# Weight-product steps of `kb` issued between the indexer's tiles, and three selection rounds moved behind the fox attention

## Chip, cores, metric

One core of a Trainium2 chip runs the whole kernel. The metric is the device time of one execution in microseconds (us), as a median over runs.

## What is computed

Two transformer blocks over 512 tokens of width 1024. The change lies in the first one:

```
h = rmsnorm(x); proj = h @ w_in
qa, ka, va, gate_a, qi, ki, wi, qb, kb, vb, fb, gate_b = split(proj)
# branch A: sparse attention. Indexer scores choose 128 keys per query
score[t,s] = sum_h wi[t,h] * relu(qi[t,h] . ki[s])     # 8 index heads of 64
sel = top_k(score, 128); softmax attention of qa over the chosen ka, va
# branch B ("fox"): logits[t,s] = qb.kb/8 + c[t] - c[s],  c = cumsum(log_sigmoid(fb + b))
# then gates, merge, norms, and the second block (two more attentions, a feed-forward layer)
```

## The kernel before, in words

Each engine has an instruction stream written out by hand in program order, and semaphores join them. There is no planner that reorders: what stands first in an engine's stream runs first, and a waiting instruction holds everything behind it.

**Weight products.** Weights come in chunks of up to 128x2048 numbers (`plan_weights`). Chunks 0 to 3 belong to `qi`, 4 to `sm`, 5 and 6 to `qb`, 7 and 8 to `kb`, 9 and 10 to `vb`, 11 and 12 to `qa`. SP's `load(c)` (L487 to L495) fetches a chunk, ScalarE (ACT) makes its rounded high part (`hi_through`, L644), GpSimd (POOL) the remainder (`lo_through`, L570), and TensorE (PE) multiplies: three matmuls of 128x512 for each of 8 row blocks and 4 output tiles, so 32 steps of 3 for a 512 wide unit (`gemm`, `part`, L1438). There are two buffers for each of raw, high and low. `load(c)` waits until chunk c-2 has been split; the high part of c waits until PE has used c-2. The outputs of a unit stand in PSUM banks 0 to 3.

**Order in the stretch of the change.** PE: `qb`; transposes of the indexer's queries (`t.qi`, 8 tiles of 4 transposes, banks 4 to 7 twice) and keys (`t.ki`, 2 tiles); 24 score tiles `idx` (head h, query block 1 to 3, two matmuls each, L1557, banks 4 to 7); `t.ka`; `cum` (the cumulative sum of log f, L1565); `kb`; `vb`; then the fox attention. ACT: it copies `qb` out of PSUM (L655), splits the index keys (`twice_high` on `kdI`, L707), applies relu to the `idx` tiles (L747), splits chunks 8 and 9, copies `cum` out as `cT` (L655), then `kb`, then splits chunk 10 and so on. VectorE (DVE): low halves of `kdI` (L1080), two small scalings (L1139, L1141), copies of `t.qi` and `t.ki` (L1006), the weighted sum of the score tiles into `sc` (L1160, L1163), three causal masks (L1168), a copy of `t.ka`, then `top_rounds(ROUNDS_FIRST)`: each round is three MAX8 (L1178) and three MATCH_REPLACE8 (L1182). Behind them `split_pair(0)` (L1057) rounds the first head pair of `qbT` and `kbT` into `tQ` and `tK`. The other rounds, up to 16 in all, follow the fox attention on DVE, ahead of the mask scaling L1204, the rope of `qa` (L951 to L985) and its low halves `spA` (L1073).

**POOL's order** is a loop at L573 to L579: for `qb` and then `kb`, first the low parts of all chunks up to two beyond the unit's first (8 for `qb`, 10 for `kb`), then four scalings of the unit's tiles by the norm (L579). Then it makes the low halves of pair 0 (L601).

**SP's order**: `load(9)`; then, in the same queue, it waits until `cT` is out of PSUM, stores it to DRAM (L525), waits for that, loads two rows of it spread over all partitions (`cB`, L498), and only then comes `load(10)`. After `load(12)` it waits for pair 0's halves and issues 12 small DMAs that stack two heads into `fQ` and `fK` (`stack_head`, L508 and L509). The fox attention's first matmuls (L1480) wait for the first six.

Of the kernel before, what the change touches and what calls it, by code (L numbers as in the profile page):

```python
# [27 lines left out]
NB = S // P  # L28
# [124 lines left out]
CHUNKS, UNITS = plan_weights()  # L153
# [27 lines left out]
NU = NB * H  # L181

PAIR_HI_AT, PAIR_LO_AT = {1: 1, 5: 2, 13: 3}, {0: 1, 3: 2, 11: 3}
ROUNDS_FIRST = 10
PT_W = NB * (NB + 1)
RING = 5

# [3 lines left out]
def plan_banks():  # L191

    count = [0] * 8
    use = {}

    def fill(stage, banks):
        use[stage] = []
        for b in banks:
            use[stage].append((b, count[b]))
            count[b] += 1  # L200

    four = [0, 1, 2, 3]

    def attention(name):
        a = ATT[name]
        use[name + ".l"], use[name + ".t"], use[name + ".o"] = [], [], []
        for i in range(NU):
            for stage, b in ((".l", (4, 5, 2)[i % 3]), (".t", (6, 7, 3)[i % 3])):
                use[name + stage].append((b, count[b]))
                count[b] += 1  # L210
        for h in range(H):
            use[name + ".o"].append((h % 2, count[h % 2]))
            count[h % 2] += 1

    fill("qi", four); fill("norm1", [6, 7]); fill("sm", four)
    fill("qb", four)
    fill("t.qi", [4, 5, 6, 7] * 2); fill("t.ki", [4, 5])
    fill("idx", [4 + i % 4 for i in range(24)])
    fill("t.ka", [4, 5]); fill("cum", [6])
    fill("kb", four); fill("vb", four)  # L220
    attention("fox")
    fill("qa", four); fill("ga", four); fill("gb", four)
    fill("t.qa", [4, 5, 6, 7] * 2)
    attention("dsa")
    for n in ("ya0", "ya1", "yb0", "yb1", "m0", "m1", "m2", "m3", "wo0", "wo1", "e0"):
        fill(n, four)
    fill("norm2", [6, 7]); fill("e1", four); fill("pg0", four); fill("pg1", four)
    fill("norm3", [6, 7])
    fill("sq", four); fill("norm4", [6, 7]); fill("skv", four)
    fill("ql", four); fill("kvl", four)  # L230
    fill("t.sq", [4, 5, 6, 7] * 2); fill("t.sk", [4, 5, 6, 7])
    fill("t.cq", [4, 5, 6]); fill("t.ck", [7, 4])
    attention("swa")
    fill("uq0", four); fill("ukv0", four); fill("t.mq0", [4, 5, 6, 7])
    fill("uq1", four); fill("t.mk0", [4, 5, 6, 7])
    fill("ukv1", four); fill("t.mq1", [4, 5, 6, 7]); fill("t.mk1", [4, 5, 6, 7])
    attention("mla")
    for n in ("za0", "za1", "zb0", "zb1", "n0", "n1", "n2", "n3", "wp0", "wp1"):
        fill(n, four)
    fill("f0", four); fill("norm5", [6, 7])  # L240
    for i in range(1, DFF // 256):
        fill(f"f{i}", four)
    fill("xr", list(range(8))); fill("down", list(range(8)))
    return use


USE = plan_banks()


def build(nc, dram, out):  # L250
    ctx = ExitStack()
    with ctx:
        def sb(name, shape, dt=F32):
            return ctx.enter_context(nc.sbuf_tensor(name, shape, dt))
# [31 lines left out]
        aH = sb("aH", [P, KD, S], F32R)  # L286
        aL = sb("aL", [P, KD, S], F32R)
# [135 lines left out]
        def wait_filled(eng, stage, i):  # L423
            b, n = USE[stage][i]
            eng.wait_ge(filled[b], n + 1)
# [5 lines left out]
        def bank_of(stage, i):  # L431
            return bank[USE[stage][i][0]]
# [201 lines left out]
        def _(act):  # L634
# [17 lines left out]
            def evac(stage, i, dst, src=None, scale=1.0):  # L652
                wait_filled(act, stage, i)
                src = bank_of(stage, i)[:] if src is None else src
                empties(act.activation(dst, src, ACT.Copy, scale=scale), stage, i)  # L655
# [77 lines left out]
            ahead("qb")  # L733
            for j in range(NB):
                evac("qb", j, qbT[:, j, :])
            act.wait_ge(roped, 3)
            twice_high(kdI[:, 0], sm[:, :, SM_KI:SM_KI + DH])
            wait_filled(act, "t.ki", 1)
# [202 lines left out]
        def _(dve):  # L941
# [243 lines left out]

            top_rounds(ROUNDS_FIRST)

# [14 lines left out]
            softmax("fox", sp, pT, fox_bias)  # L1202
            top_rounds(TOPK // 8 - ROUNDS_FIRST)
            link(dve.tensor_scalar(sc[:], sc[:], TAKEN * 0.9, NEG, ALU.is_gt, ALU.mult))  # L1204
# [182 lines left out]
        def _(pe):  # L1387
# [6 lines left out]
            def fills(ins, stage, i):  # L1394
                ins.then_inc(filled[USE[stage][i][0]], 1)

            def gemm(unit, in_hi, in_lo, token_major, in_ready=None, between=None, k_first=0, by_rows=False):

                first, n_chunks, _, _ = UNITS[unit]
                for c in range(first, first + n_chunks):
                    if c != first + n_chunks - 1 or by_rows:

                        for k in range(CHUNKS[c][0]):
                            if between and CHUNKS[c][3] + k == UNITS[unit][2] - 1:
                                between()
                            for j in range(4):
                                part(unit, c, j, in_hi, in_lo, token_major, in_ready, k_first, k, k + 1)
                    else:  # L1410
                        for j in range(4):
                            part(unit, c, j, in_hi, in_lo, token_major, in_ready, k_first, 0, CHUNKS[c][0])

            def part(unit, c, j, in_hi, in_lo, token_major, in_ready, k_first, k0, k1):

                first, n_chunks, total, n = UNITS[unit]
                if k0 == 0 and j == 0:
                    pe.wait_ge(w_hi_ready, c + 1)
                    pe.wait_ge(w_lo_ready, c + 1)
                if c == first and k0 == 0:  # L1420
                    open_bank(unit, j)
                out_b = bank_of(unit, j)
                wh, wl = w_view(w_hi, c), w_view(w_lo, c)
                for k in range(k0, k1):
                    kk = CHUNKS[c][3] + k
                    if in_ready and j == 0:
                        in_ready(kk)
                    ah, al = in_hi[:, k_first + kk, :], in_lo[:, k_first + kk, :]
                    if token_major:
                        tok = slice(j * P, (j + 1) * P)  # L1430
                        o = out_b[:, 0:n]
                        pairs = ((ah[:, tok], wh[:, k, :]), (ah[:, tok], wl[:, k, :]), (al[:, tok], wh[:, k, :]))
                    else:
                        col = slice(j * P, (j + 1) * P)
                        o = out_b[:, :]
                        pairs = ((wh[:, k, col], ah), (wh[:, k, col], al), (wl[:, k, col], ah))
                    for m, (l, r) in enumerate(pairs):
                        ins = pe.matmul(o, l, r, start=(kk == 0 and m == 0), stop=(kk == total - 1 and m == 2),  # L1438
                                        skip_group_check=True)
                if kk == total - 1:  # L1440
                    fills(ins, unit, j)
                elif j == 3 and k1 == CHUNKS[c][0]:
                    ins.then_inc(w_used, 1)
# [15 lines left out]
            def turn_tile(stage, i, src, rows=P):  # L1459

                o = open_bank(stage, i)
                for b in range(NB):
                    ins = pe.transpose(o[0:rows, b * P:(b + 1) * P], src(b), ident[:])
                fills(ins, stage, i)
# [76 lines left out]
            pe.wait_ge(cst_landed, 32)  # L1541
            pe.wait_ge(half_ready, 1)
            pe.wait_ge(split_lo, NB)
            for j in range(H):
                turn_tile("t.qi", j, lambda b: spI[:, b, j, :].bitcast(F32))
            pe.wait_ge(split_lo, NB + 2)
            for j in range(2):
                turn_tile("t.ki", j, lambda b: kdI[:, j, b, :].bitcast(F32))
            for j in range(H):
                wait_emptied(pe, "t.qi", j)  # L1550
            for j in range(2):
                wait_emptied(pe, "t.ki", j)
            for i in range(24):
                h, b = i // 3, 1 + i % 3
                o = open_bank("idx", i)[:, 0:(b + 1) * P]
                for m in range(2):
                    ins = pe.matmul(o, qiS[:, h, b * P:(b + 1) * P], kiS[:, m, 0:(b + 1) * P], start=m == 0, stop=m == 1)  # L1557
                fills(ins, "idx", i)
            pe.wait_ge(split_lo, NB + 4)
            for j in range(2):  # L1560
                turn_tile("t.ka", j, lambda b: kdI[:, j, b, :].bitcast(F32))
            pe.wait_ge(logf_ready, 1)
            o = open_bank("cum", 0)
            for jb in range(NB):
                ins = pe.matmul(o[0:H, :], lf[:, 3, jb * H:(jb + 1) * H], tab("cum")[:, (3 - jb) * P:(3 - jb) * P + S],  # L1565
                                start=(jb == 0), stop=(jb == NB - 1))
            fills(ins, "cum", 0)
            gemm("kb", aH, aL, False)
            gemm("vb", aH, aL, True)
            attention("fox", stacked(lambda h: fQ[:, h % 2, :], lambda h, m: fK[:, h % 2, m, :]),  # L1570
                      lambda h, kb, m: vbS[:, m, kb, (h // 2) * P:(h // 2 + 1) * P], sp, pT, "vb")
# [140 lines left out]
```

## Time and profile before

| | us |
|---|---|
| Median of 2 runs | 1342.22 (1342.12 to 1342.32) |
| Profiled execution, its own time | 1343.0 |
| Its span, first to last instruction | 1341.2 |
| PE busy in the span | 1242.0 (93%) |
| DVE, ACT, POOL busy | 603.9, 558.0, 549.0 |
| Mean granted PE clock | 0.972 of full speed |

In the rows below, "busy" counts an instruction from its start to its modelled end, and matmuls overlap, so that neighbouring matmuls of 128x512 start 0.23 us apart although each is shown with 0.39. Text in square brackets is idle time of the engine before the row, and what ended it. All times of day are us from the start of the span.

### The profile page before, as it was taken

The numbers are of one execution on the slowest core, as the hardware profiler recorded it, in microseconds if no ns is written. First come the engines' busy times: TensorE is split into PE (matmuls) and PEld (weight loads), VectorE is DVE, ScalarE is ACT, GpSimd is POOL, SyncE is SP. The second block draws the span as 40 slices with busy tenths as digits, with TensorE's granted clock in tenths as the row PEclk, the third lists the DMA queues.
The fourth block names the chain that finished last, engine by engine and source line by source line (L and its number), as shares of the span: only waits on it lengthen the run. The fifth ranks groups of instructions, "written<-read, shape, count | busy, mean of one in ns | idle before, by whom it ended". The sixth has DMA issues, their size and how long they took to land.

```text
span 1341.2 us, 15931 instructions
## 1 busy us (share of the span) xinstructions
PE 1242.0 (93%) x5982; PEld 1032.4 (77%) x5982; DVE 603.9 (45%) x1447; ACT 558.0 (42%) x987; POOL 549.0 (41%) x272
## 2 busy tenths in 40 slices
PE   6989799987999898789797889999999999999997
PEld 4868578876888787679686778887878888888886
DVE  6579686084024517476778830244523131221003
ACT  5442472495333444444683663333432222222112
POOL 4325534553343424323244734434334434343441
PEclk9999699998999999889899999999999999999999
DMA  7203642200422212232002004222323333322221
GB/s 235 77 32 111 162 106 94 63 33 32 172 95 95 94 63 94 95 110 57 32 17 95 1 32 157 94 94 95 95 82 107 94 94 95 95 95 110 94 94 63
DMA packets 71084, 119.20 MB, mean 89 GB/s; under 512 B 5593, under 2 KB 33113, under 8 KB 70625
## 3 DMA queue, kind: packets, MB, share of 16 engines
q1 hardware_dynamic: 71008, 118.19, 27.3%
q8 instruction: 48, 0.79, 0.2%
q14 instruction: 28, 0.22, 0.1%
HBM read 107.67 MB, written 4.21 MB: 83 GB/s over the span
## 4 chain that ended last, share of the span: by engine, by line
PE 76%; DVE 12%; ACT 4%; issue 3%; DMA 2%; POOL 2%; SPq 1%; DVEq 0%; POOLq 0%; ACTq 0%
PE bank L1438 61%; PE bank L1679 9%; PE bank L1511 3%; DVE sc L1182 1%; DVE m L1178 1%; PE bank L1480 1%; PE bank L1493 1%; DVE yB L951 1%; ACT sc L691 1%; DMA fK<-kbT 1%; DVE sp L1020 1%; DVE tmp L1235 1%; DVE sc L1020 1%; DMA w_raw<-in_w_in 1%; SPq L508 1%
## 5 line engine op out<-in xcount | busy, mean ns | idle before, releaser
L570 POOL TENSOR_TENSOR w_lo<-w_raw,w_hi 128x2048 fp32r<-128x2048 f32 (+5 forms) x99 | 430.1, 4345 | 659.9 <-ACT w_hi L644 659.9
L1438 PE MATMUL bank<-aH,w_hi 128*128 128x512 f32 x800 | 312.4, 391 | 5.6 <-DVE aL L1247 3.9
L1438 PE MATMUL bank<-aH,w_lo 128*128 128x512 f32 x800 | 312.0, 390 | 0.0
L1438 PE MATMUL bank<-aL,w_hi 128*128 128x512 f32 x800 | 311.8, 390 | 0.0
L644 ACT ACTIVATE w_hi<-w_raw 128x2048 fp32r<-128x2048 f32 (+5 forms) x99 | 178.1, 1799 | 301.2 <-PE bank L1438 218.8
L1438 PEld LDWEIGHTS bank<-aH,w_hi 128*128 128x128 f32 x800 | 150.6, 188 | 39.3 <-issue 7.5
L1438 PEld LDWEIGHTS bank<-aH,w_lo 128*128 128x128 f32 x800 | 150.5, 188 | 31.5
L1438 PEld LDWEIGHTS bank<-aL,w_hi 128*128 128x128 f32 x800 | 150.6, 188 | 30.9
L1438 PE MATMUL bank<-uH,w_hi 128*128 128x512 f32 x256 | 102.1, 399 | 15.1 <-DVE uL L1222 5.5
L1438 PE MATMUL bank<-w_hi,aH 128*128 128x512 f32 (+4 forms) x256 | 91.7, 358 | 20.4 <-POOL w_lo L570 9.5
L951 DVE TENSOR_TENSOR sg<-bank,rB 128x512 f32<-128x512 f32 x32 | 22.1, 689 | 188.2 <-PE bank L1438 188.0
L1438 PE MATMUL bank<-uL,w_hi 128*128 128x512 f32 x256 | 100.9, 394 | 0.0
L1438 PE MATMUL bank<-uH,w_lo 128*128 128x512 f32 x256 | 100.9, 394 | 0.0
L1438 PE MATMUL bank<-w_lo,aH 128*128 128x512 f32 (+4 forms) x256 | 90.0, 351 | 0.0
L1438 PE MATMUL bank<-w_hi,aL 128*128 128x512 f32 (+4 forms) x256 | 89.7, 350 | 0.0
L951 DVE TENSOR_TENSOR fg<-bank,rB 128x512 f32<-128x512 f32 x22 | 15.1, 691 | 127.2 <-PE bank L1438 127.2
L1438 PEld LDWEIGHTS bank<-w_hi,aH 128*128 128x128 f32 x256 | 49.7, 194 | 29.1 <-issue 20.3
L1438 PEld LDWEIGHTS bank<-uH,w_hi 128*128 128x128 f32 x256 | 48.8, 191 | 28.3 <-issue 11.2
L1679 PE MATMUL bank<-w_hi,fH 128*128 128x512 f32 x176 | 68.5, 389 | 0.8 <-ACT xT L655 0.8
L1679 PE MATMUL bank<-w_lo,fH 128*128 128x512 f32 x176 | 68.5, 389 | 0.0
L1679 PE MATMUL bank<-w_hi,fL 128*128 128x512 f32 x176 | 68.5, 389 | 0.0
L1042 DVE TENSOR_TENSOR pT<-bank,pT 128x256 fp32r<-128x256 f32 (+3 forms) x128 | 58.3, 458 | 5.9 <-ACT pT L685 5.9
(279 smaller groups left out, 1975.5 us busy)
## 6 DMA issues: line engine op xcount, KB each, us to landing
w_raw<-in_w_in SPq DMA_DIRECT2D x24, 1024.0 KB, 5.1
w_raw<-in_w_gate SPq DMA_DIRECT2D x22, 512.0 KB, 3.9
w_raw<-in_w_up SPq DMA_DIRECT2D x22, 512.0 KB, 4.8
w_raw<-in_w_down SPq DMA_DIRECT2D x11, 1024.0 KB, 4.9
w_raw<-in_w_merge SPq DMA_DIRECT2D x8, 1024.0 KB, 4.9
w_raw<-in_w_out SPq DMA_DIRECT2D x8, 1024.0 KB, 5.0
w_raw<-in_w_ple_gate SPq DMA_DIRECT2D x4, 1024.0 KB, 4.9
fK<-kbT SPq DMA_DIRECT2D x24, 128.0 KB, 2.7
```

Of the source, the lines that this page charges most:

```text
L508: sp_.dma_start(dst[0:DH].bitcast(F32), top.bitcast(F32)).then_inc(head_landed[h % 2], 16)
L570: pool.tensor_tensor(out=w_lo[:, c % 2, 0:n], in0=w_raw[:, c % 2, 0:n], in1=w_hi[:, c % 2, 0:n].bitcast(F32), op=ALU.subtract).then_inc(w_ ...
L644: act.activation(w_hi[:, c % 2, 0:n], w_raw[:, c % 2, 0:n], ACT.Copy).then_inc(w_hi_ready, 1)
L691: act.activation(s, s, ACT.Exp, bias=nbias[:, i:i + 1], scale=scale, accum_out=sums[:, i:i + 1]).then_inc(exped, 1)
L951: return dve.tensor_tensor(out=o, in0=a, in1=b, op=ALU.mult)
L1020: empties(dve.tensor_tensor_reduce(out=sc_[:, i % RING, 0:n], in0=bank_of(name + ".l", i)[:, 0:n], in1=k_bias(h, b), scale=1.0, scalar=-3e ...
L1042: empties(dve.tensor_tensor(out=p_views(a, u, pt, 1), in0=t_view(a, u), in1=p_views(a, u, pt, 0).bitcast(F32), op=ALU.subtract), name + ". ...
L1178: ins = dve.max(out=m8[:, b - 1, :], in_=sc[:, lo:hi])
L1182: ins = dve.match_replace(out=sc[:, lo:hi], in_to_replace=m8[:, b - 1, :], in_values=sc[:, lo:hi], imm_value=TAKEN)
L1438: ins = pe.matmul(o, l, r, start=(kk == 0 and m == 0), stop=(kk == total - 1 and m == 2), skip_group_check=True)
L1511: ins = pe.matmul(o[:, cols], values(h, kb, vp), probs, start=(kb == 0 and m == 0), stop=(kb == 2 and m == 2), skip_group_check=True)
L1679: ins = pe.matmul(bank_of("down", i)[:], l[:, kk, tok], r[:, k, col], start=(kk == 0 and m == 0), stop=(kk == NF - 1 and m == 2))
```

## The change

`kb` gets its PSUM banks right behind `qb`. ACT splits chunk 8 right behind its copies of `qb`. The 32 steps of `kb` are issued one at a time: four behind the odd tiles of `t.qi`, two behind the tiles of `t.ki`, 24 behind the score tiles, two behind the tiles of `t.ka`; the `gemm("kb", ...)` goes. Seven rounds stand ahead of fox and nine behind it, where there were ten and six.

```diff
-ROUNDS_FIRST = 10
+ROUNDS_FIRST = 7
@@ plan_banks
-    fill("qb", four)
+    fill("qb", four); fill("kb", four)
     fill("t.qi", [4, 5, 6, 7] * 2); fill("t.ki", [4, 5])
     fill("idx", [4 + i % 4 for i in range(24)])
     fill("t.ka", [4, 5]); fill("cum", [6])
-    fill("kb", four); fill("vb", four)
+    fill("vb", four)
@@ block.scalar
             for j in range(NB):
                 evac("qb", j, qbT[:, j, :])
+            hi_through(UNITS["kb"][0] + 1)
             act.wait_ge(roped, 3)
             twice_high(kdI[:, 0], sm[:, :, SM_KI:SM_KI + DH])
@@ block.tensor
+            kb_at = [0]
+            def kb_step():
+                c, k, j = kb_steps[kb_at[0]]
+                part("kb", c, j, aH, aL, False, None, 0, k, k + 1)
+                kb_at[0] += 1
+            kb_steps = [(c, k, j) for c in (UNITS["kb"][0], UNITS["kb"][0] + 1) for k in range(CHUNKS[c][0])
+                        for j in range(NB)]
             for j in range(H):
                 turn_tile("t.qi", j, lambda b: spI[:, b, j, :].bitcast(F32))
+                if j % 2:
+                    kb_step()
             pe.wait_ge(split_lo, NB + 2)
             for j in range(2):
                 turn_tile("t.ki", j, lambda b: kdI[:, j, b, :].bitcast(F32))
+                kb_step()
...
                 fills(ins, "idx", i)
+                kb_step()
             pe.wait_ge(split_lo, NB + 4)
             for j in range(2):
                 turn_tile("t.ka", j, lambda b: kdI[:, j, b, :].bitcast(F32))
+                kb_step()
...
             fills(ins, "cum", 0)
-            gemm("kb", aH, aL, False)
             gemm("vb", aH, aL, True)
```

## Rows read from the trace of the kernel before

**Rows 1.** Stages by window: busy of PE, PEld, DVE, ACT, POOL; clock; DMA share; GB/s

```profile
73.00:82.00 9.00, 5.66 (x42) 4.35 (x41) 7.50 (x16) 2.54 (x7) 0.00 (x0) 1.00 0.05 17
...
140.30:145.00 4.70, 0.16 (x1) 0.16 (x1) 0.75 (x1) 1.96 (x2) 3.44 (x1) 0.71 0.84 195
```

**Rows 2.** Chain of waits, 60 to 160 us: start, us, what

```profile
75.53 4.88 DVE qiS L1006 x8
...
136.10 0.44 DVE tQ L1057
```

**Rows 3.** PE in order of time: transposes, scores, cum, first product, fox

```profile
76.28 2.45 PE L1463 MATMUL bank<-ident,spI 128*128 128x128 f32 x16 [1.38 <-DVE qiS L1006]
78.76 1.16 PE L1463 MATMUL bank<-ident,kdI 128*128 128x128 f32 x8
81.86 1.41 PE L1557 MATMUL bank<-kiS,qiS 128*128 128x256 f32 x7 [1.93 <-DVE kiS L1006]
...
92.91 3.59 PE L1565 MATMUL bank<-cst,lf 128*8 128x512 f32 x8
...
144.84 0.69 PE L1480 MATMUL bank<-fK,fQ 128*128 128x128 f32 x2 [4.59 <-DMA fK<-kbT]
```

**Rows 4.** Line L1438 between 96 and 141: ns min/median/max, first and last start

```profile
L1438 PE MATMUL bank<-aH,w_hi x32: 389/389/499, 96.4 to 117.6; 128*128 128x512 f32 x32
...
L1438 PE MATMUL bank<-w_hi,aH x32: 389/389/389, 118.3 to 139.4; 128*128 128x512 f32 x32
```

**Rows 5.** ACT in order of time

```profile
73.68 0.71 ACT L707 ACTIVATE kdI<-sm 128x256 fp32r<-128x256 f32 x2
...
109.53 0.57 ACT L655 ACTIVATE cT<-bank 8x512 f32<-8x512 f32 x1
...
119.59 1.92 ACT L644 ACTIVATE w_hi<-w_raw 128x2048 fp32r<-128x2048 f32 x1 [0.47 <-DMA w_raw<-in_w_in]
```

**Rows 6.** POOL in order of time

```profile
95.14 4.73 POOL L570 TENSOR_TENSOR w_lo<-w_raw,w_hi 128x2048 fp32r<-128x2048 f32 x1 [26.18 <-ACT w_hi L644]
99.82 5.19 POOL L579 TENSOR_TENSOR qbT<-qbT,rB 128x512 f32<-128x512 f32 x4
...
126.16 5.06 POOL L579 TENSOR_TENSOR kbT<-kbT,rB 128x512 f32<-128x512 f32 x4
...
211.82 4.62 POOL L570 TENSOR_TENSOR w_lo<-w_raw,w_hi 128x2048 fp32r<-128x2048 f32 x1 [6.01 <-ACT w_hi L644]
```

**Rows 7.** DVE in order of time

```profile
74.43 0.76 DVE L1080 TENSOR_TENSOR kdI<-sm,kdI 128x256 fp32r<-128x256 f32 x2 [10.66 <-ACT kdI L707]
75.11 0.17 DVE L1139 TENSOR_SCALAR sm<-sm 128x32 f32<-128x32 f32 x1
...
95.45 7.16 DVE L1168 TENSOR_TENSOR sc<-sc,cst 128x128 f32<-128x128 f32 x3
102.64 1.29 DVE L1006 CAST kaS<-bank 128x512 fp32r<-128x512 f32 x2
103.85 1.47 DVE L1178 MAX8 m<-sc 128x8 f32<-128x256 f32 x3
...
215.36 1.70 DVE L1204 TENSOR_SCALAR sc<-sc 128x1152 f32<-128x1152 f32 x1
```

**Rows 8.** Windows around an idle time of PE: columns as in rows 1

```profile
23.00:26.00 3.00, 0.34 (x2) 0.00 (x0) 3.00 (x1) 2.98 (x4) 3.00 (x2) 1.00 0.00 0
26.00:29.50 3.50, 3.40 (x8) 2.69 (x9) 3.50 (x2) 0.41 (x1) 3.50 (x1) 0.53 0.65 185
```

**Rows 9.** Weight loads of PE among the score tiles

```profile
83.83 0.99 PEld L1557 LDWEIGHTS bank<-kiS,qiS 128*128 128x128 f32 x6
```

**Rows 10.** SP's queue in order of time

```profile
111.61 0.83 SPq L498 DMA_DIRECT2D cB<-cum_scratch  x2
112.54 14.11 SPq L495 DMA_DIRECT2D w_raw<-in_w_in  x3
```

**Rows 11.** DVE behind the fox attention

```profile
255.88 2.50 DVE L1073 TENSOR_TENSOR spA<-tmA,spA 128x512 fp32r<-128x512 f32 x4 [27.77 <-ACT spA L702]
```

## Prediction, before the changed kernel was run

> **What bounds the kernel now.** I read the page's busy shares first: PE is busy 93% of the span, so only stretches where PE stands are worth anything. The windows of the stretch [rows 1] show two. From 73 to 82 PE is busy for 5.66 of 9.00 us, while it waits for DVE to copy the transposed queries out. From 140.3 to 145.0 it does nothing, and the reader is to see that the DMA share there is 0.84: head stacks are on their way. The chain of waits [rows 2] tells who is late in each: DVE's copies of `qiS` from 75.53, and at the end the pair cast `tQ` at 136.10, directly behind the last selection round on DVE, and then a DMA into `fK` [rows 3]. Fox starts at 144.84 after 4.59 us of idle PE [rows 3], so 8.74 us lie between `tQ` and fox. Behind the rounds the score phase of 24 tiles runs from 81.86 to 92 [rows 3]; the product `kb` fills PE until `vb` starts at 118.3 [rows 4].
>
> So the start of fox is set by the latest of three chains: DVE's rounds (136.10 today), the scaled `kbT` on POOL (126.16 + 5.06 = 131.22 today [rows 6]), and PE's `vb` (140.25 today). The change touches all three. I follow each to its new time.
>
> **1. Chunk 8 goes ahead of the index keys on ACT.** `hi_through` now stands between the last copy of `qb` and the split of `kdI`, which today starts at 73.68 [rows 5]. It costs one L644, 1.92 us [rows 5]; what queues behind it on ACT is `kdI`, and DVE waits for that. `kdI` is split at 76.3 instead of 74.4. Its weights are there: SP fetches them while `qb` runs. POOL starts the low part of chunk 8 at 75.7, runs 4.62 us [rows 6] to 80.3, and then goes on with four scalings of `qbT` of 1.3 us each (5.19 in all [rows 6]) to 85.5. Today all this happens at 95 to 105, behind the scores.
>
> **2. DVE's low halves of `kdI` meet POOL.** At 76.3 DVE has two tensor_tensor of `kdI`, 0.76 us together [rows 7]. The causal masks L1168 show what POOL does to such instructions: three of 128x128 took 7.16 us [rows 7], from 95.45, just behind POOL's start at 95.14, to 102.6: the first ended when POOL's 4.73 us did, the next two each after one more scaling [rows 6, 7]. Put at 76.3: the first ends at 80.4, the second at 81.7. Two small tensor_scalar follow (L1139 and L1141, 0.4 us together undisturbed, the first of them in [rows 7]). Whether they wait too is not shown for their shape. The nearest row is L1204, one tensor_scalar with one SBUF input: it took 1.70 us, and ended 0.6 us after POOL's 4.62 from 211.82 [rows 6, 7]. Bounds: 0.4 us and 2.6 us (two scalings); I take 2.6. The copies of `qiS` then start at 84.4 instead of 75.53, 8.9 later. The copies themselves read PSUM and are not slowed (`kaS` took 1.29 for two beside POOL's scalings [rows 6, 7]).
>
> The Trainium skill, "SBUF — State Buffer", section "Who interferes with whom", says that VectorE and GpSimd share a port pair under an exclusive lock: a VectorE instruction with two SBUF inputs, or a one-input one in a 2-port mode, blocks fully against a GpSimd instruction that reads SBUF. The trace agrees with the first half by 7.16 us for three small masks. By this rule the two small scalings do wait, which gives the 2.6; if only the two-input half held, the result would come out 2.2 lower. The rule also turns the sum: without any lock it would be no gain and no loss, which is a rival below.
>
> **3. PE until the scores.** PE issues `t.qi` 0 to 3 and steps 0 and 1 by 76.2, then stands until DVE has emptied a bank at 85.1. A tile of transposes takes 0.46 (two in 1.16 with its tail, four in 1.91 at 73 [rows 3]), a step (139.4 - 118.3) / 31 = 0.68 [rows 4]. Left are six tiles (2.8) and four steps (2.7): 90.6. But the granted clock falls after such a stand: after the idle time at 23 to 26 it was 0.53 for 3.5 us (the level of 1.2 GHz for nearly all of it, instead of 2.4) [rows 8]. That does half the work of 3.5 us: +1.75. Scores start at 92.4 instead of 81.86. The steps do fill 4 us here, but the stand has grown from 3.3 us to about 9.
>
> **4. Scores with 24 steps between.** One head of three tiles needs 0.99 us of PE (six loads [rows 9]), three steps 2.04; eight heads 24.3, to 116.7. DVE and ACT, which paced this phase at 10 us, now have room. Then two `t.ka` and two steps 2.3, to 119.0; `cum` 3.5 [rows 3], to 122.5. So `kb` is complete at 119.0, where it was complete when `vb` started at 118.3; `vb` could start at 122.5, where it was 118.3. All of what `kb` hides in the scores is spent on the later start, and `cum`, which was at 92.91, now stands behind it.
>
> **5. The late `cum` holds chunk 10.** This is the step that I think decides. SP loads chunk 10 only after `cT` is stored and reloaded [rows 10]. Today `cT` ends at 110.10 and ACT gets chunk 10 at 119.59 (it waited for the DMA for its last 0.47 us [rows 5]): 9.49 us, of which 7.0 from the issue at 112.54 [rows 10]. In the new order ACT has split chunk 9 by 118.6, copies `cT` at 122.6 to 123.2, and gets chunk 10 at 132.7. High 1.92, low 4.62 with 0.1 between: 139.3. POOL scales `kbT` only behind that low part: +5.06 [rows 6] = 144.4. Plus the 8.74 from `tQ` to fox: **153.1**, against 144.84.
>
> **6. The two other chains.** DVE: three masks now come before POOL's next split starts (0.9 instead of 7.16), `kaS` is out at 119.0, a round takes (136.10 - 103.85) / 10 = 3.225 us [rows 2, 7], seven 22.6: 141.6. The three rounds saved are hidden under 144.4. PE: chunk 9's low part ends at 123.3, half of `vb` (16 steps, 10.9) at 134.2, then it stands 5 us for chunk 10 until 139.3, and the other half with 1.75 of low clock ends at 152.0. Both come earlier than 153.1, PE by 1.1 us only. That gap being short, fox may start at the full clock; I give nothing for it, at most 2 us.
>
> **7. Behind fox.** Nine rounds instead of six: 9.7 us more on DVE. DVE stood 27.77 us before `spA` [rows 11], waiting for ACT. 18.1 are left, and the rope, now at about 227 in today's times, no longer needs to meet POOL's split. Cost nothing. If that cover were gone it would be up to 9.7. No DMA moves there, and all weights behind chunk 11 keep their distance from fox.
>
> **Sum.** Fox starts 153.1 - 144.84 = 8.3 us later, and nothing behind it gives that back. On the profiled execution (1343.0, with a span of 1341.2 in it) this makes 1351.3; the median of the runs shown lies 0.8 below the profiled one: **1350.5**. The terms' own range is +4.3 (small scalings unhindered, no low clock) to +11, so 1346.5 to 1353.
>
> **Rivals.**
> - *No lock at 76.* If DVE's halves slip in before POOL (0.6 us decide), copies start at 77.4, scores at 83.8, `cT` ends at 114.6, chunk 10 at 124.1, `kbT` at 135.8, rounds at 133: fox at 144.6. No change, 1342. For it: only that ACT's `kdI` is just 0.6 behind POOL. Against it: the masks, in the same order, 0.3 apart, lost. 0.12.
> - *Faster: the rounds decide, as they do today.* If in addition chunk 10 were not late (landing by 119), fox would follow the rounds: 133.2 + 8.74 = 142.0, 2.8 us earlier, 1339.4. It decides from the point where `cT` to chunk 10 takes under 4 us; the 9.49 of today speaks against it, and that today's chain of waits runs through the rounds speaks for it. 0.09.
> - *Slower: the interleaving itself costs PE.* Each change between a score tile and a step could lose the 0.11 us by which one first matmul of the `kb` product is longer than the rest (0.499 beside 0.389 [rows 4]): 48 changes make 5.3, with everything behind: 1355.8. The rows of steady tiles speak against it. 0.12.
> - *The cover behind fox is gone* (DVE's nine rounds and rope reach `spA`): that takes 18 us of DVE work more than I see, and then costs up to the 9.7 of the three rounds: 1360. 0.03.
>
> The likeliest case holds 0.62, and 0.02 is for what I don't see. Two per cent, 27 us, is about what a measurement of this kernel can tell from no change, and no case comes near it: faster 0.01, same 0.97, slower 0.02. The range takes the no-change case and the dearer interleaving: 1341 to 1357.
>
> **What would show it.** Right: `qiS` copies at about 84 with L1080 stretched to 5 us behind POOL's L570; PE standing some 9 us before its second block of `t.qi`; `cT` at 123; an idle PE of some 5 us in the middle of `vb`, ended by POOL's `w_lo`; rounds done before `kbT` is scaled; fox at 153; DVE still idle for some 18 us before `spA`. Wrong: L1080 at 0.4 us each (step 2), chunk 10 on ACT less than 8 us behind `cT` (step 5), score heads taking more than 3.2 us (step 4), or the chain running through L1182 into `tQ`.

## The result, and the profile after

Slower by 0.7%: the changed kernel has a median of 1353.56 us (1350.24 to 1362.2, 11 runs), the one before, run beside it again, 1344.35 (1342.12 to 1346.81, 10 runs). The ratio is 1.0072, with a 95% interval of 1.0053 to 1.0091; by it 9.7 us were lost, where 8.3 were forecast. As a time, 1350.5 was forecast; of the 3.1 us by which the median lies above it, 2.1 are the kernel before itself, which had 1342.22 over two runs and has 1344.35 over ten. The profiled execution took 1350.58, its span is 1348.8.

That span is only 7.6 over the old one, because this execution came to its first transpose of `t.qi` at 70.70, the one of before at 72.99. The 2.29 us lie ahead of everything the change touches, in the first product, and are an accident of the two profiles: in the nine profiles of this document the first transpose comes between 70.58 and 74.23, whatever the kernel. So from here on stretches are compared from that first transpose, called T0. **F** is the time from T0 to fox's first matmul: 144.84 - 72.99 = 71.85 before [rows 3], 152.40 - 70.70 = 81.70 after.

| us after T0 | before | forecast | after |
|---|---|---|---|
| first copy of `qiS` starts (DVE) | 2.54 | 11.4 | 11.28 |
| first score tile (PE) | 8.87 | 19.4 | 19.28 |
| `cT` out of PSUM (ACT) | 37.11 | 50.2 | 50.95 |
| ACT starts chunk 10 | 46.60 | 59.7 | 60.40 |
| last selection round ahead of fox (DVE) | 63.07 | 68.6 | 69.82 |
| `kbT` scaled (POOL) | 58.23 | 71.4 | 71.87 |
| end of `vb` (PE) | 67.26 | 79.0 | 80.97 |
| F | 71.85 | 80.1 | 81.70 |
| first `qa` matmul, behind fox | 125.39 | | 135.14 |
| end of the span | 1268.2 | | 1278.1 |

The last three rows: 9.85, 9.75 and 9.9 us over before. The whole loss is there when fox starts, and nothing behind it adds or gives back.

The start of the loss is in DVE's timeline of the changed kernel, with POOL's beside it:

```profile
73.94 4.22 DVE L1081 TENSOR_TENSOR kdI<-sm,kdI 128x256 fp32r<-128x256 f32 x1 [12.45 <-ACT kdI L707]
78.09 1.48 DVE L1081 TENSOR_TENSOR kdI<-sm,kdI 128x256 fp32r<-128x256 f32 x1
79.49 1.23 DVE L1140 TENSOR_SCALAR sm<-sm 128x32 f32<-128x32 f32 x1
80.76 1.19 DVE L1142 TENSOR_SCALAR lf<-lf 128x32 f32<-128x32 f32 x1
...
116.05 0.70 DVE L1169 TENSOR_TENSOR sc<-sc,cst 128x128 f32<-128x128 f32 x3
```

```profile
73.38 4.51 POOL L570 TENSOR_TENSOR w_lo<-w_raw,w_hi 128x2048 fp32r<-128x2048 f32 x1 [6.70 <-ACT w_hi L644]
77.84 1.44 POOL L579 TENSOR_TENSOR qbT<-qbT,rB 128x512 f32<-128x512 f32 x1
79.25 1.44 POOL L579 TENSOR_TENSOR qbT<-qbT,rB 128x512 f32<-128x512 f32 x1
80.65 1.26 POOL L579 TENSOR_TENSOR qbT<-qbT,rB 128x512 f32<-128x512 f32 x1
```

The two low halves of `kdI` took 5.62 instead of 0.76 [rows 7], the two small scalings 1.23 and 1.19 instead of 0.17 and 0.18: four instructions in a row, each of which ends within 0.3 us after one of POOL's. The masks, 7.16 before, took 0.70, since POOL was idle beside them. The trace agrees with the rule of the Trainium skill that the prediction weighed ("SBUF — State Buffer", "Who interferes with whom"), and the small scalings, with one SBUF input each, waited too. For such an instruction the rule asks for a 2-port mode; no view here shows the mode in which they ran.

PE in order of time shows the two stands:

```profile
82.73 1.97 PE L1464 MATMUL bank<-ident,spI 128*128 128x128 f32 x8 [8.72 <-DVE qiS L1007]
84.35 0.78 PE L1439 MATMUL bank<-aH,w_hi 128*128 128x512 f32 x1
...
89.98 0.47 PE L1571 MATMUL bank<-kiS,qiS 128*128 128x256 f32 x2 [0.27 <-DVE kiS L1007]
...
117.43 3.60 PE L1581 MATMUL bank<-cst,lf 128*8 128x512 f32 x8
122.27 0.47 PE L1439 MATMUL bank<-w_hi,aH 128*128 128x512 f32 x1 [1.25 <-ACT kbT L655]
...
137.77 0.77 PE L1439 MATMUL bank<-w_hi,aH 128*128 128x512 f32 x1 [4.33 <-POOL w_lo L570]
```

8.72 us of stand ahead of the fifth `t.qi` tile, where it was 1.38 [rows 3]; 4.33 in the middle of `vb`, where there was none. (A stand is time in which PE has nothing it may start.) Behind the first, the granted clock was 0.57 for 3.3 us, behind the second 0.50 for 3.3 us (windows of the changed kernel, columns as in [rows 1]):

```profile
74.00:82.70 8.70, 0.01 (x1) 0.00 (x0) 8.63 (x6) 0.00 (x0) 8.70 (x5) 0.77 0.00 0
82.70:86.00 3.30, 3.27 (x14) 2.98 (x15) 2.96 (x5) 0.00 (x0) 0.43 (x1) 0.57 0.00 0
137.70:141.00 3.30, 3.23 (x8) 2.59 (x9) 2.79 (x9) 0.00 (x0) 3.30 (x3) 0.50 0.65 186
```

The second half of the loss is in ACT's and SP's order of time:

```profile
115.12 1.91 ACT L644 ACTIVATE w_hi<-w_raw 128x2048 fp32r<-128x2048 f32 x1
121.06 0.59 ACT L655 ACTIVATE cT<-bank 8x512 f32<-8x512 f32 x1 [4.03 <-PE bank L1581]
121.56 2.00 ACT L655 ACTIVATE kbT<-bank 128x512 f32<-128x512 f32 x4
131.10 1.92 ACT L644 ACTIVATE w_hi<-w_raw 128x2048 fp32r<-128x2048 f32 x1 [7.54 <-DMA w_raw<-in_w_in]
```

```profile
121.67 0.36 SPq L525 DMA_DIRECT2D cum_scratch<-cT  x1
123.16 0.83 SPq L498 DMA_DIRECT2D cB<-cum_scratch  x2
124.09 13.97 SPq L495 DMA_DIRECT2D w_raw<-in_w_in  x3
```

ACT waited 7.54 us for chunk 10, against 0.47 [rows 5], and the distance from `cT`'s end to it is 131.10 - 121.65 = 9.45, the 9.49 of before. POOL's low part and its scalings of `kbT` follow, and DVE, done with its rounds 2.14 us before, waits for them (the profile names no releaser for `tQ`, but it starts 0.09 us after the last scaling's end at 142.57):

```profile
133.09 4.53 POOL L570 TENSOR_TENSOR w_lo<-w_raw,w_hi 128x2048 fp32r<-128x2048 f32 x1 [11.44 <-ACT w_hi L644]
137.58 4.99 POOL L579 TENSOR_TENSOR kbT<-kbT,rB 128x512 f32<-128x512 f32 x4
```

```profile
139.84 0.68 DVE L1183 MATCH_REPLACE8 sc<-m,sc 128x512 f32<-128x512 f32 x1
142.66 0.43 DVE L1058 CAST tQ<-qbT 128x512 fp32r<-128x512 f32 x1 [2.14 <-issue]
```

Behind fox, DVE with its nine rounds still stood 25.16 us before `spA`, against 27.77 [rows 11]:

```profile
232.49 3.42 DVE L1205 TENSOR_SCALAR sc<-sc 128x1152 f32<-128x1152 f32 x1
...
263.33 1.29 DVE L1074 TENSOR_TENSOR spA<-tmA,spA 128x512 fp32r<-128x512 f32 x2 [25.16 <-ACT spA L702]
```

### The profile page after: what moved, and what is told of

Its sections match the earlier page's. It is cut to its first block, busy times and chain, and to the rows that moved or that the text cites. A ratio compares the mean times of both kernels' runs of the same rounds, so it can differ in the third digit from the quotient of the medians.

```text
span 1348.8 us, 15931 instructions
## 1 busy us (share of the span) xinstructions
PE 1242.7 (92%) x5982; PEld 1033.7 (77%) x5982; DVE 604.8 (45%) x1447; ACT 559.3 (41%) x987; POOL 548.4 (41%) x272
## 4 chain that ended last, share of the span: by engine, by line
PE 79%; DVE 8%; issue 4%; ACT 4%; POOL 3%; SPq 1%; DMA 1%; DVEq 0%; POOLq 0%; ACTq 0%
PE bank L1439 63%; PE bank L1694 8%; PE bank L1512 3%; PE bank L1481 1%; PE bank L1494 1%; PE bank L1464 1%; DVE yB L952 1%; ACT sc L691 1%; POOL w_lo L570 1%; DVE tmp L1236 1%; DVE sp L1021 1%; POOL sc L589 1%; PE bank L1571 1%; DVE sc L1021 1%; SPq L508 1%
```

## Experiments

The theory after the result: POOL's early low part of chunk 8 stops DVE and starts the scores late; the late `cum` then holds chunk 10; the saved rounds are hidden. The rivals: the interleaving costs PE, or the rounds behind fox do, or chunk 10 alone. Seven kernels. All give F in us after T0 from their profile; the times are against the kernel before on the same chip (medians 1344.61 for the first four, 1344.11 for the others). Microseconds over or under it are worked out from the ratio of each run. The medians' differences agree with them within 1.2 us but in two kernels, which are named.

**Ten rounds ahead of fox in the changed kernel.**

```diff
-ROUNDS_FIRST = 7
+ROUNDS_FIRST = 10
```

> The changed kernel with ten rounds ahead of fox and six behind it, as before. F is the time from the first transpose of t.qi to fox's first matmul: 71.9 us before, 81.7 in the changed kernel. My theory (late start of the scores, then late chunk 10, rounds hidden by 2 us): the ten rounds end 9.7 later, at about 150, and now decide: F 88 to 90, the time 16 to 18 us over the kernel before. Rival A (the loss comes from moving rounds behind fox): F 81.7 and less time than the changed kernel. Rival B (rounds are hidden anyway): no difference from the changed kernel, 9 to 10 us over before.

F 88.61, median 1361.33, ratio 1.013 (1.0097 to 1.0164), or 17.5 us over before. The last round ends at 79.89 after T0, and the pair cast stands directly behind it:

```profile
152.89 0.67 DVE L1183 MATCH_REPLACE8 sc<-m,sc 128x512 f32<-128x512 f32 x1
153.60 0.43 DVE L1058 CAST tQ<-qbT 128x512 fp32r<-128x512 f32 x1
```

Both rivals fall: moving the rounds is not where the loss comes from, it holds it down by some 7 us. With ten rounds the rest of the change costs 17.5 us instead of 9.7.

**Seven rounds alone, in the kernel before.**

```diff
-ROUNDS_FIRST = 10
+ROUNDS_FIRST = 7
```

> The kernel before with seven rounds ahead of fox and nine behind it, nothing else. My theory: today's chain of waits runs through the rounds; with three fewer, POOL's scaled kbT (131.2) and PE's vb (140.25) decide, F 67 to 68 instead of 71.9, the time 4 to 5 us under the kernel before. Rival A (rounds behind fox cost time): slower than before, by up to 9.7. Rival B (rounds are hidden anyway): the same within 0.5.

F 68.21, 3.6 earlier than before and close to what was expected; the rounds end at 53.39, `tQ` waits for `kbT` until 58.31, and PE's `vb` ends at 67.27. But the median is 1340.59, ratio 0.9985 (0.9964 to 1.0005): 2.0 us under before by the ratio (4.0 by the medians), not told apart from nothing, where 4 to 5 were expected. In its profile fox itself took longer: 56.0 us from its first matmul to the first of `qa`, against 53.5 before, so that `qa` starts 1.1 earlier only. It was lost from 178.4 to 184.4 us, where PE was busy for 3.95 of 6 us at a granted clock of 0.75. PE stood 2.05 us there for a DMA into `fK`, from 178.64, and the clock was low behind it; why the DMA came late is open. One profile each is thin for it: fox took 57.1 in the run with ten rounds, and 53.4 to 54.5 in the seven other profiles.

**Index keys first, chunk 8 behind them, in the changed kernel.**

```diff
-            hi_through(UNITS["kb"][0] + 1)
             act.wait_ge(roped, 3)
             twice_high(kdI[:, 0], sm[:, :, SM_KI:SM_KI + DH])
+            hi_through(UNITS["kb"][0] + 1)
```

> The changed kernel, but ACT splits the index keys kdI first and chunk 8 right behind them, so that DVE's low halves start ahead of POOL's split of chunk 8. My theory (the port shared by DVE and POOL starts the loss): L1081 takes 0.8 us instead of 5.6 and the small scalings 0.4 instead of 2.4, the scores start 7.5 to 9 us earlier, everything behind follows, F 73 to 74.5, the time 1 to 2.5 us over before. Rival (the interleaving of steps and tiles is what costs): F stays above 79, the time 7 us or more over before.

F 71.79, median 1343.50, ratio 0.9996 (0.9983 to 1.001). One line moved takes the whole loss away. DVE in order of time:

```profile
72.01 0.76 DVE L1081 TENSOR_TENSOR kdI<-sm,kdI 128x256 fp32r<-128x256 f32 x2 [10.67 <-ACT kdI L707]
72.69 0.18 DVE L1140 TENSOR_SCALAR sm<-sm 128x32 f32<-128x32 f32 x1
72.90 0.18 DVE L1142 TENSOR_SCALAR lf<-lf 128x32 f32<-128x32 f32 x1
73.12 4.88 DVE L1007 CAST qiS<-bank 128x512 fp32r<-128x512 f32 x8
...
79.77 2.88 DVE L1081 TENSOR_TENSOR kdI<-sm,kdI 128x256 fp32r<-128x256 f32 x2
```

DVE slips in ahead of POOL; the eight copies out of PSUM, 4.88 us as before, run beside POOL unhindered; only the later pair of `kdI` meets it (2.88), where PE no longer waits. Scores start at 9.37, with six of the 32 steps of `kb` done by then. That is 0.5 later than before, and F is 1.2 us better than the best that was expected. From the first score tile to the masks it is 26.1 us, as in the changed kernel (13.6 before, without steps between the tiles): a head with its three steps takes 3.13, and 3.04 is the sum of its parts. With the interleaving in place and F back at 71.8, the rival that the interleaving makes the loss falls.

**Chunk 10 ahead of `cum` on SP, in the changed kernel.**

```diff
-                if c == UNITS["vb"][0]:
+                if c == UNITS["vb"][0] + 1:
                     wait_emptied(sp_, "cum", 0)
```

> The changed kernel, but SP issues the load of chunk 10 ahead of the store and reload of cum instead of behind them. My theory: ACT splits chunk 10 right behind its copies of kb, PE's stand of 4.3 us in the middle of vb goes and kbT is scaled 7 us earlier, but then the seven rounds decide at 140.5 instead of 142.6: F 79 to 80, the time 7 to 8 us over before. Rival (chunk 10 alone makes the loss): the time 3 us or less over before. Rival (chunk 10 has no part): the same as the changed kernel.

F 80.16, median 1352.91, ratio 1.0049 (1.0025 to 1.0073), 6.6 us over before by the ratio (8.3 by the medians); this interval overlaps that of the changed kernel. ACT starts chunk 10 at 54.34 instead of 60.40, `kbT` is scaled at 65.98 instead of 71.87, `vb` ends at 75.19 instead of 80.97. But F gains 1.5 only, since now the rounds decide; the pair cast stands directly behind them:

```profile
142.50 0.68 DVE L1183 MATCH_REPLACE8 sc<-m,sc 128x512 f32<-128x512 f32 x1
143.22 0.43 DVE L1058 CAST tQ<-qbT 128x512 fp32r<-128x512 f32 x1
```

Chunk 10 was the last in the changed kernel, by 2 us, and the rounds are next. But these rounds end at 71.39, not at 69.82 as in the changed kernel, because the scores start at 20.81 and not at 19.28. The stand ahead of them is the same, 8.72 us; the low clock behind it lasted twice as long in this profile. The first two rows are of this run, the third is of the changed kernel:

```profile
83.80:86.80 3.00, 2.99 (x11) 2.66 (x12) 2.94 (x5) 0.00 (x0) 0.42 (x1) 0.50 0.00 0
86.80:89.80 3.00, 3.00 (x12) 2.59 (x11) 1.38 (x2) 0.00 (x0) 0.00 (x0) 0.50 0.02 5
85.70:88.70 3.00, 3.00 (x22) 2.63 (x21) 1.98 (x3) 0.00 (x0) 0.00 (x0) 1.00 0.03 5
```

An estimate from these numbers: with the scores at 19.28 and the rounds at 69.82, F would have been about 69.9 + 8.7 = 78.6, 3.1 under the changed kernel. The two cures together, below, gain the same 3.1 over keys first alone.

**Both cures.** Keys first on ACT and chunk 10 first on SP, in the changed kernel.

```diff
-            hi_through(UNITS["kb"][0] + 1)
             twice_high(kdI[:, 0], sm[:, :, SM_KI:SM_KI + DH])
+            hi_through(UNITS["kb"][0] + 1)
...
-                if c == UNITS["vb"][0]:
+                if c == UNITS["vb"][0] + 1:
```

> The changed kernel with both cures: the index keys ahead of chunk 8 on ACT, and chunk 10's load ahead of cum on SP. F is the time from the first transpose of t.qi to fox's first matmul: 71.9 us before, 81.7 changed, 71.8 with the keys first alone. My theory (two causes in a row, then the rounds): kbT is scaled at 56 us instead of 62, PE's vb ends at 63 without its stand, and the seven rounds, over at 60, decide: F 68 to 69.5, the time 1.5 to 3.5 us under before. Rival (chunk 10 is hidden once the keys go first): F 71 to 72, as with the keys first alone.

F 68.69, median 1340.89, ratio 0.9972 (0.9959 to 0.9985), 3.8 us under before, where at most 3.5 were expected; F is where the theory had it. `kbT` is scaled at 54.47, `vb` ends at 63.71, the rounds at 59.92.

**Both cures, and five rounds ahead of fox.**

```diff
-ROUNDS_FIRST = 7
+ROUNDS_FIRST = 5
```

> The two cures, and five rounds ahead of fox with eleven behind it. My theory: the rounds are over at 53.5, the scaled kbT decides at 56, F 65 to 66, and DVE still stands some 18 us before spA behind fox; the time 4 to 7 us under before. Rival (eleven rounds behind fox come onto the path): no better than the two cures with seven rounds, or slower. Rival (fox takes longer when it starts earlier, as it did by 2.5 us in the run with seven rounds alone): F 65 to 66 but half of it gone by the start of the qa product.

F 64.17, median 1336.49, ratio 0.9935 (0.9918 to 0.9953): 8.7 us under the kernel before, the best of all, and more than the 4 to 7 that were expected. The first `qa` matmul comes at 118.46, 6.9 before that of the kernel before, so nearly all of F's 7.7 stays. DVE still stands 17.07 us before `spA`:

```profile
249.81 2.50 DVE L1074 TENSOR_TENSOR spA<-tmA,spA 128x512 fp32r<-128x512 f32 x4 [17.07 <-ACT spA L702]
```

PE's `vb` ends 0.46 us before fox begins; all three chains are now within reach of each other.

```profile
137.17 0.39 PE L1439 MATMUL bank<-w_hi,aL 128*128 128x512 f32 x1
138.02 0.44 PE L1481 MATMUL bank<-fK,fQ 128*128 128x128 f32 x2 [0.46 <-DMA fK<-kbT]
```

**Chunk 8 early, alone, in the kernel before.**

```diff
+            hi_through(UNITS["kb"][0] + 1)
             act.wait_ge(roped, 3)
```

> The kernel before with one line of the change: ACT splits chunk 8 ahead of the index keys; no interleaving, ten rounds. My theory (shared port): L1080 takes 5.6 us instead of 0.8, the two small scalings 2.4 instead of 0.4, the copies of qiS start at 11.3 us after the first transpose instead of 2.5, the scores at 17 to 19 instead of 8.9, the masks take 0.7 instead of 7.2, PE's vb ends at 76 and F is 76 to 77.5: 4 to 6 us over before. Rival (the interleaving on PE delays the scores): scores at about 11 (the 1.9 us of ACT alone), F 72 to 73, the time within 1 us of before.

F 76.77, median 1350.06, ratio 1.0045 (1.003 to 1.0061), 6.0 us over before. Scores start at 17.85, `vb` ends at 76.25. DVE, without any interleaving on PE:

```profile
74.35 5.61 DVE L1081 TENSOR_TENSOR kdI<-sm,kdI 128x256 fp32r<-128x256 f32 x2 [12.46 <-ACT kdI L707]
79.89 1.23 DVE L1140 TENSOR_SCALAR sm<-sm 128x32 f32<-128x32 f32 x1
81.16 1.19 DVE L1142 TENSOR_SCALAR lf<-lf 128x32 f32<-128x32 f32 x1
```

The same four stretched instructions, from this one line. With the index-keys run this shows the first cause from both sides.

## Why the prediction was right

**Steps 1 and 2** (the lock at the index keys) came out within 0.15 us (copies of `qiS` at 11.28, forecast 11.4), and the runs with that line moved and with that line alone show them. Of the bounds of 0.4 and 2.6 for the small scalings it was the upper: 1.23 and 1.19.

**Step 3** (PE's stand and the low clock) was right: scores at 19.28 against 19.4, a clock of 0.57 over 3.3 us. The "no lock" rival fell with it: DVE was 0.6 us behind POOL, and lost. Its price was sound: it put fox at 144.6 in times of the kernel before, 71.6 after T0, and the run with the keys first, in which DVE does start ahead of POOL, has 71.79.

**Step 4** was 0.7 short: `cum` started 46.73 after T0, 46.0 was forecast. A head with its three steps took 3.13 us, not 3.04. The rival of a costly interleaving is thus real in kind but 0.7 in size, not 5.3.

**Step 5**, which I took to decide, did: 9.45 from `cT` to chunk 10, and DVE waited 2.14 us for `kbT` behind its rounds. The rounds were close behind, as forecast (2.8 us; 2.05 measured). So the run with chunk 10 loaded first could give back little: 1.5 us at F, some 3.1 without its longer low clock. The cause was named rightly as the last one; the late scores carry the loss.

**Step 6**: the rounds ended 1.2 later than forecast, still hidden. PE's `vb` ended 2.0 later, and 0.7 us ahead of fox: of this 0.8 is there because its second half started 67.07 after T0 and not 66.3, and 1.2 because that half took 13.9 us (137.77 to 151.67) and not 12.7. The low clock was taken at 1.75 us of lost work; 16 undisturbed steps take 10.9, so it was 3.0. The clock was still at 0.57 from 141 to 144. I had also missed a wait: `vb` could not start when POOL's low part of chunk 9 ended, at 121.65, because the copy of `kb` out of its bank stood behind `cT` on ACT. The stand of 1.25 us ahead of 122.27 is 0.6 longer for it. It cost nothing, since PE stood 4.33 us for chunk 10 afterwards.

**Step 7**: right that the three rounds behind fox cost nothing, and the cover was larger than forecast, 25.16 us and not 18.1. Before, DVE had also stood 4.41 us for `qa`'s copies and been stopped by POOL for 4.4 in the rope (L985 took 4.83 instead of 0.42). The rounds fill that time: 9.7 - 4.41 - 4.4, plus 1.7 by which the mask scaling (L1205, 3.42 beside POOL's split of a chunk) is longer now, is the 2.6 that went.

**The size.** 9.85 at F against 8.3. The parts: 0.5 by the time `kbT` is scaled (step 4's 0.7, less small gains), and 1.0 between `tQ` and fox (9.74, not 8.74). The prediction carried the 8.74 over without a bound, and named no term for the +11 at the upper end of its terms' range. Two per cent, which it took for the least that can be told from no change, was too coarse: the interval tells 0.7% from it. In SP's order of time one of the six small DMAs of head 0 took 1.59 us to issue instead of 0.60:

```profile
148.38 0.60 SPq L508 DMA_DIRECT2D fK<-kbT  x1
149.02 1.59 SPq L509 DMA_DIRECT2D fK<-kbT  x1
```

This is no accident of one profile. From `tQ` to fox it is 9.5 to 9.9 us in the five profiles in which the pair cast waits for `kbT` (changed, seven rounds alone, keys first, five rounds, chunk 8 early alone), and 8.7 in the four in which it stands directly behind a round (before, ten rounds, chunk 10 first, both cures). The traces show what falls into the gap. Besides the kernel's own DMAs the profile lists a queue that it calls "instruction" (q8), with one packet every 13 to 45 us here. In the changed kernel one stands at 149.05, just as the long issue begins, and the share of time in which the DMA engines are busy falls from 0.93 to 0.27 (windows of 1 us, then the queue's row for the first of them):

```profile
149.00:150.00 1.00, 1.00 (x6) 0.83 (x5) 0.29 (x1) 0.68 (x1) 1.00 (x1) 1.00 0.93 215
150.00:151.00 1.00, 1.00 (x6) 0.84 (x5) 0.46 (x1) 0.00 (x0) 0.38 (x1) 1.00 0.27 57
q8 instruction: 1, 0.02, 7.4%
```

In each of the five profiles such a packet falls among the first six DMAs. In four of them one of the six takes 1.40 to 1.73 us to issue; with five rounds it is the seventh, at 0.96, and fox begins 2.62 us after the sixth was issued, not 1.76. In each of the four others the last such packet came 2.3 to 6.5 us ahead of the first of the six. In all nine it comes 2.4 to 5.1 us before the end of `vb` on PE, and the pair cast comes 8.8 to 9.2 us before that end in the five, at most 4.2 us before it in the four: a cast that is early against `vb` runs into the packet. That fits all nine profiles, but no run moved the packet, and whose instructions it carries is not shown.

## What to carry to other kernels

Work put between other work on an idle engine brings along what feeds it: here the matmuls were cheap, and their operand's split on POOL stopped DVE at the head of the chain. Before moving such a feeder ahead, look for what DVE does at that moment with inputs in SBUF, and let the small instruction on the path go first. When several chains end close together (here within 3 us), undoing one shows only the distance to the next; the gain came when all were shortened, keys first, chunk 10 first and two rounds fewer.

## What had not been expected of the hardware

DVE's instructions get through one at a time between POOL's. Four short ones in a row, 1.1 us together undisturbed, took 8.0, because each ended only behind a POOL instruction of its own (4.5 us, then 1.4, 1.4 and 1.3). Even the ones of 128x32 did. Copies out of PSUM in the same place ran at full rate (4.88 us for eight, beside POOL or not).

The time at a low granted clock behind the same stand of PE, 8.72 us, was about 3 us in the changed kernel's profile and 6 in that of the run with chunk 10 first. One profile each tells no cause, but it moved the scores by 1.5 us, as much as that run's whole gain at F.
